# Final combine of a one-step hybrid backbone: the column weights of tiles 1 to 4 on GpSimd, the outputs issued from SyncE

## The chip, the cores and the metric

The kernel runs on one core of a Trainium2 chip. The metric is the device time of one execution in microseconds (us). A core has five engines that run their own instruction streams and meet only in semaphores: TensorE (PE in the profile; PEld is its weight load), VectorE (DVE), ScalarE (ACT), GpSimd (POOL) and SyncE (SP). Data moves between HBM and the on-chip memory (SBUF) by DMAs, which an engine's queue issues.

## The reference, cut to what matters

One layer of a backbone over 128 context tokens and 512 latent tokens, each of 1024 columns. A mixer (mLSTM heads and a Hyena long convolution) is followed by a mixture of 16 experts of which each token takes two. The end of the layer is what the change touches:

```
def rms_norm(x, g):
    y = xf * lax.rsqrt(jnp.mean(xf * xf, axis=-1, keepdims=True) + EPS)
    return (y * g).astype(x.dtype)
...
    act = jax.nn.silu(hg) * hu * gates[:, :, None]
    moe = jnp.einsum('tef,efd->td', act, p['w_down'])
...
    x = x + g2 * rms_norm(hier_moe(h, p), p['g_norm'][3])
```

So for each token: the two chosen experts' rows are weighted and added (y), y is scaled by one over the root of its mean square, multiplied column by column with g2 times the norm's gain, and added to x. The last two factors form one row of 1024 column weights, one for context tokens and one for latent tokens.

## The kernel before, in words

The 640 tokens are 5 tiles of 128 tokens (tile 0 is context, tiles 1 to 4 latent), a token per partition. All engines' programs are written out by hand, each in one function (`_(sp)`, `_(pool)`, `_(act)`, `_(dve)`, and TensorE's). The order on an engine is the order in its function; across engines it is set by semaphores. The helper `link` makes an instruction increment a semaphore and makes its engine wait for that increment before it goes on, so on VectorE, ScalarE and (where it is used) GpSimd each linked instruction ends before the next begins.

The expert stage goes over groups of 32 rows, sorted by expert. GpSimd gathers each group's rows with an indirect DMA, TensorE multiplies, and ScalarE stores each group's 32 result rows in the DRAM tensor `expert_output` (L851). SyncE loads the experts' weights. When the last rows are stored, ScalarE's `all_stored` (L871) lets GpSimd begin the final combine:

- GpSimd issues ten indirect DMAs (L545), two per tile, which gather for each token the rows of its two experts into `ypair[t]`.
- ScalarE multiplies the first of the two with its routing weight (`first_pick`, L876), and signals `comb_s`.
- VectorE adds the second, weighted (L1428, in `weigh(t)`), and signals `comb_v`; then it multiplies the sum with the column weights `gr2` into `fin[t]` (L1429). `gr2` has one row for context and one for latent tokens, broadcast to all partitions by two DMAs of SyncE much earlier (L428).
- ScalarE squares the sum with a running total over the columns (L883) and takes the root (L884); `comb_rs`.
- VectorE takes the reciprocal (L1437) and fuses: `fin[t]` times it plus `x2` (L1438), and signals `fin_ready`.
- GpSimd issues the store of tile t (L551) when `fin_ready` has reached t + 1, and waits for all stores at the end.

On VectorE the order is weigh(0), then for each t: weigh(t+1), reciprocal(t), fuse(t). On ScalarE: pick(0), then for each t: pick(t+1), square(t), root(t). All operands here are of 128 partitions by 1024 columns in fp32 and lie in SBUF.

Two further semaphores that the diff touches are not in the combine. `decay_ready` tells ScalarE that VectorE has edited `neg_decay` in the first stage (L905); `x2_copied` tells TensorE that VectorE has copied a half of `h2T` for the last tile of the output projection (L1270, L1837).

Of the kernel before, what the change touches and what calls it, by code (L numbers as in the profile page):

```python
# [9 lines left out]
ALU = mybir.AluOpType  # L10
# [3 lines left out]
P = 128  # L14
# [86 lines left out]
def emit(nc, a, stack):  # L101
# [166 lines left out]
    def rt(*shape):  # L268
# [24 lines left out]

    names = """ld_setup ld_mlp ld_w3 ld_hybias ld_dft ld_x ld_late ld_gate ld_state ld_rowctx ld_rowlat
        ld_x2 ld_route ld_gr2 rows_stored y_zeroed out_stored  all_stored
        ada_done ada_row ada_t mod_ready setup_t cols_ready cvec_ready mlp_done arg_ready hid_ready ones_ready x_sq x_rstd xn_ready decay_ready
        win_ready filt_done filt_read spec_read sq_ready sq_done lanes_read norm_done norm_sqrt norm_cols comb_done ab_ready modA_ready modB_ready
        xt_done xt_a xt_d hy_done taps_ready conv_a conv_d tp_done tp_read fw_done fe_read fo_read mul_done iv_done iv_read
        pack_t packT_ready qk_done qk_read kt_done x2_copied gate_done gate_read gt_done gt_read row_a row_ready m_ready
        qrow_ready qc_read dec_done vo_done vo_read consts_ready  # L300
        e_ready w_ready s_done p_ready kw_ready inter_done inter_read intra_done num_ready upd_done st_ready
        h_ready hsq hss hrs yml_ready yt_done yt_read wo_done wo_sq wo_ss wo_rs x2_sq x2_rs h2_ready h2t_done h2t_read
        lg_done rt_v rt_exp pos_done idx_done tiles_ready route_ready
        idx_taken xg_ready gu_done silu_ready act_ready at_t aT_d down_done y_a y_d
        comb_s comb_v comb_rs fin_ready act_chain dve_chain pool_chain""".split()
    S = {n: sem(n) for n in names}
    ld_max = [sem(f"ld_max{i}") for i in range(2)]
    h2_stored = [sem(f"h2_stored{i}") for i in range(2)]
# [65 lines left out]
    @block.sync  # L374
    def _(sp):
        sp.dma_start(ident, a["ident"]).then_inc(S["ld_setup"], 16)
        sp.dma_start(feat, a["features"]).then_inc(S["ld_mlp"], 16)
        sp.dma_start(w1sb, a["hy_f_w1"][0]).then_inc(S["ld_mlp"], 16)
        sp.dma_start(w2sb, a["hy_f_w2"][0]).then_inc(S["ld_mlp"], 16)
        sp.dma_start(b1col[:, 0:1], a["hy_f_b1"][0].rearrange("(n o) -> n o", o=1)).then_inc(S["ld_mlp"], 16)  # L380
        sp.dma_start(b1col[:, 1:2], a["hy_f_b2"][0].rearrange("(n o) -> n o", o=1)).then_inc(S["ld_mlp"], 16)
        sp.dma_start(w3e[0:FH, :], a["hy_f_w3"][0]).then_inc(S["ld_w3"], 16)
        sp.dma_start(w3e[FH:FH + 1, :], a["hy_f_b3"]).then_inc(S["ld_w3"], 16)
        sp.dma_start(consts, a["columns"]).then_inc(S["ld_w3"], 16)
        sp.dma_start(neg_decay, a["hy_decay"].rearrange("l o s c -> l (o s c)").broadcast_to((P, 4 * MW)))\
            .then_inc(S["ld_w3"], 16)
        for n, src in enumerate(chunks):
            if n >= 3:
                done, count = freed[n - 3]
                sp.wait_ge(S[done], count)  # L390
            piece = n in ADA_AT
            sp.dma_start(ada_slot[n % 3] if piece else slot[n % 3], src).then_inc(ring_full[n % 3], 16)
            if n == 1:
                sp.dma_start(dft_l.rearrange("p b h f -> p b (h f)"), a["dft_l"].rearrange("(b p) f -> p b f", p=P))\
                    .then_inc(S["ld_dft"], 16)
                sp.dma_start(dft_c.rearrange("p h t -> p (h t)"), a["dft_c"]).then_inc(S["ld_dft"], 16)
            if n == 4:
                sp.dma_start(x_raw[:, 0, :], xp_t).then_inc(S["ld_x"], 16)
                sp.dma_start(x_raw[:, 1:NT, :], xs_t).then_inc(S["ld_x"], 16)
            if n == 8:  # L400
                sp.wait_ge(S["ld_dft"], 32)
                sp.dma_start(idft_l.rearrange("p b h t -> p b (h t)"), a["idft_l"].rearrange("(b p) f -> p b f", p=P))\
                    .then_inc(S["ld_dft"], 16)

        def expert(e):

            srcs = (a["w_gate"][0, e].rearrange("(p k) f -> p k f", p=P), a["w_up"][0, e].rearrange("(p k) f -> p k f", p=P),
                    a["w_down"][0, e].rearrange("(k p) d -> p k d", p=P))
            for i, src in enumerate(srcs):
                shape = (FF // P, D) if i == 2 else (KD, FF)  # L410
                yield area(set_at[e % 3][i], *shape), src, w_full[e % 3][i]

        for i, (dst, src, full) in enumerate(expert(0)):

            done, count = freed[NCHUNK - 3 + i]
            sp.wait_ge(S[done], count)
            sp.dma_start(dst, src).then_inc(full, 16)
        sp.wait_ge(h2_stored[0], 16 * 3)
        sp.wait_ge(h2_stored[1], 16 * 2)
        sp.wait_ge(S["wo_done"], 2 * NT)  # L420
        for dst, src, full in expert(1):
            sp.dma_start(dst, src).then_inc(full, 16)
        sp.wait_ge(S["h2_ready"], NT)
        for dst, src, full in expert(2):
            sp.dma_start(dst, src).then_inc(full, 16)
        sp.wait_ge(S["tiles_ready"], 2)
        for g in range(2):
            sp.dma_start(gr2[:, g, :], row_dram[6 + g:7 + g, :].broadcast_to((P, D))).then_inc(S["ld_gr2"], 16)  # L428
        for e in range(3, NE):
            used = sp.value_load(tiles_i[0:1, 15 + e:16 + e], min_val=2, max_val=GROUPS + 1)  # L430
            for (dst, src, full), done in zip(expert(e), ("gu_done", "gu_done", "down_done")):
                sp.wait_ge(S[done], used)
                sp.dma_start(dst, src).then_inc(full, 16)

    @block.gpsimd
    def _(pool):
# [106 lines left out]
        for t in range(NT):  # L543
            for c in range(2):
                pool.indirect_dma_start(ypair[t][:, c, :], None, y_dram,  # L545
                                        bass.IndirectOffsetOnAxis(ap=slot_i[:, c, t:t + 1], axis=0))\
                    .then_inc(comb_gather[t], 16)
        for t in range(NT):
            pool.wait_ge(S["fin_ready"], t + 1)
            dst = a["out_p"][0] if t == 0 else a["out_s"][0, (t - 1) * P:t * P, :]  # L550
            pool.dma_start(dst, fin[t]).then_inc(S["out_stored"], 16)  # L551
        pool.wait_ge(S["out_stored"], 64 + 16 * NT)


    def tap(part, blk, j):
# [11 lines left out]
    def _(act):  # L567
# [14 lines left out]
        link(A(cpad[:, :, 0:2].rearrange("p k g -> p g k"), ps[:, 7, 0:16].rearrange("p (g k) -> p g k", g=2), ACT.Silu),  # L582
             "cvec_ready")
        for layer in range(2):
            act.wait_ge(S["arg_ready"], layer + 1)
            link(A((hid1, hid2)[layer][0:FH, :], ytmp, ACT.Sin), "hid_ready")
        junk = area(W1 + 5120, D)

# [9 lines left out]
            link(A(ada_rows[third], ps[:, ADA_BANK[third], :], ACT.Copy), "ada_row")  # L598

        act.wait_ge(S["ones_ready"], 5)  # L600
        act.wait_ge(S["decay_ready"], 1)

        def win(w):
            o, t, s = w // 10, (w % 10) // 2, w % 2
# [282 lines left out]
    def _(dve):  # L887
# [5 lines left out]
        for layer in range(2):  # L893
            dve.wait_ge(S["mlp_done"], layer + 1)
            b = 1 + 2 * layer
            link(TS(ytmp[:, CTX:TOK], ps[0:FH, b, :], b1col[:, layer:layer + 1], None, ALU.add))
            link(TS(ytmp[:, 0:CTX], ps[0:FH, b + 1, 0:CTX], b1col[:, layer:layer + 1], None, ALU.add))
            link(TS(qtmp, ytmp, 1.0 / (2.0 * np.pi), MAGIC, ALU.mult, ALU.add))
            link(TS(qtmp, qtmp, MAGIC, None, ALU.subtract))
            link(STT(ytmp, qtmp, -TWO_PI_HI, ytmp, ALU.mult, ALU.add))  # L900
            link(STT(ytmp, qtmp, -TWO_PI_LO, ytmp, ALU.mult, ALU.add))
            link(TS(ytmp, ytmp, PI, -PI, ALU.min, ALU.max), "arg_ready")
            if layer == 0:
                dve.wait_ge(S["ld_w3"], 64)
                link(STT(neg_decay, neg_decay, -1.0, neg_decay, ALU.mult, ALU.min), "decay_ready")  # L905
        link(dve.tensor_reduce(lane_pick, ident[:, 0:P:LANE], AX_X, ALU.add))
        link(dve.tensor_reduce(gate_fold, ident.rearrange("p (s c) -> p c s", c=LANE), AX_X, ALU.add))
        dve.wait_ge(S["ones_ready"], 5)
# [351 lines left out]
        for j in range(NT):  # L1260
            if j == 0:
                heads_sum(2)
                heads_squares(2)
                heads_norm(2)
                turn_heads(1)
            residual(j)
            if j == NT - 1:
                dve.wait_ge(S["h2t_done"], 2 * NT)
                dve.wait_ge(S["lg_done"], NT - 2)
                link(CP(h2T[:, j % 2, 4:8, :], ps[:, 6, :].rearrange("p (k t) -> p k t", t=P)), "x2_copied")  # L1270
            expert_rows(j)
            if j + 2 < NT:
                turn_heads(j + 2)
            if j + 3 < NT:
                heads_sum(j + 3)
                heads_squares(j + 3)
                heads_norm(j + 3)
# [147 lines left out]
        def weigh(t):  # L1425
            y0, y1 = ypair[t][:, 0, :], ypair[t][:, 1, :]
            dve.wait_ge(S["comb_s"], t + 1)
            link(STT(y0, y1, w12[:, 1, t:t + 1], y0, ALU.mult, ALU.add), "comb_v")  # L1428
            link(TT(fin[t], y0, gr2[:, min(t, 1), :], ALU.mult))  # L1429

        weigh(0)
        for t in range(NT):
# [2 lines left out]
            dve.wait_ge(S["comb_rs"], t + 1)  # L1435
            s = st1[:, 60 + t:61 + t]
            link(dve.reciprocal(s, s))  # L1437
            link(STT(fin[t], fin[t], s, x2[:, t, :], ALU.mult, ALU.add), "fin_ready")  # L1438

    @block.tensor  # L1440
    def _(pe):
# [391 lines left out]
        def logits(j):  # L1833
            t = out_tiles[j]
            w = wrt_lat if t else wrt_ctx
            if j == NT - 1:
                pe.wait_ge(S["x2_copied"], 1)  # L1837
            pe.wait_ge(S["h2t_read"], 2 * j + (1 if j == NT - 1 else 2))
            for k in range(KD):
                mm = M(ps[:, 7, 20 * t:20 * t + 20], h2T[:, j % 2, k, :], w[:, k, :], start=k == 0, stop=k == KD - 1)  # L1840
# [130 lines left out]
```

## Time and profile before

| | us |
|---|---|
| median of 3 runs | 931.18 (931.09 to 931.54) |
| the profiled execution, its own time | 929.58 |
| its span, first to last instruction | 927.8 |
| PE busy | 819.1 (88%) |
| DVE busy | 409.9 (44%) |
| ACT busy | 269.5 (29%) |
| POOL busy | 108.3 (12%) |

The profile records one execution. Busy time is what an engine spent in instructions of its own; shares are of the span. The chain is the work that ended last, followed back from the last instruction by what released each step. In a timeline each line is one instruction or a merged run of them: start, length, engine, line of the kernel, operation, what it writes and reads, and in brackets how long the engine had been idle before it and what ended that. GpSimd's spans are rough, and a DMA's issue on an engine is not its transfer.

### The profile page before, as it was taken

To read this page: it belongs to the slowest core of one execution; us is meant where nothing else is said; L and a number is where in the kernel's file an instruction comes from. 1 tells how busy PE (TensorE), PEld (TensorE's weight loads), DVE (VectorE), ACT (ScalarE), POOL (GpSimd) and SP (SyncE) were. 2 spreads that over 40 slices of the span, in tenths; PEclk is the share of its full clock that TensorE was granted. 3 is DMA by queue.
4 is the path that set the end of the run, shared out by engine and by line. 5 is a ranking of instruction groups with operands and counts; after the bars stand their busy time and mean duration, and the time that the engine had idled before them with its cause. 6 is when DMAs were issued, how large, how long until landed. Compare 5 with 4: busy or idle time off the path is not lost.

```text
span 927.8 us, 17180 instructions
## 1 busy us (share of the span) xinstructions
PE 819.1 (88%) x6827; PEld 445.4 (48%) x6827; DVE 409.9 (44%) x799; ACT 269.5 (29%) x539; POOL 108.3 (12%) x210
## 2 busy tenths in 40 slices
PE   3789989999999999999998999369999999999900
PEld 1223355555455456655664455335555555555500
DVE  5345541221384293375453774733333333333335
ACT  1367331211111110327222233113333333333332
POOL 3000000000001000000001000022222222222140
PEclk9899899999999999999999999579999999999965
DMA  8996010421602602023107203899999999996162
GB/s 255 413 386 242 0 35 1 182 103 78 242 31 77 197 3 91 23 72 133 24 1 267 96 24 113 330 415 423 416 416 421 416 421 421 415 419 258 40 237 113
DMA packets 40202, 191.40 MB, mean 206 GB/s; under 512 B 4417, under 2 KB 4713, under 8 KB 32530
## 3 DMA queue, kind: packets, MB, share of 16 engines
q1 hardware_dynamic: 28426, 152.50, 40.9%
q0 software_dynamic: 9168, 31.61, 10.0%
q10 hardware_dynamic: 2552, 6.50, 1.9%
q8 instruction: 42, 0.69, 0.3%
q14 instruction: 14, 0.11, 0.0%
HBM read 174.14 MB, written 16.44 MB: 205 GB/s over the span
## 4 chain that ended last, share of the span: by engine, by line
PE 81%; DVE 6%; DMA 5%; ACT 4%; issue 2%; SPq 1%; POOL 0%; DVEq 0%; ACTq 0%; POOLq 0%
PE banks L1905 19%; PE banks L1579 15%; PE banks L1916 9%; PE banks L1809 4%; PE banks L1580 4%; PE banks L1819 4%; PE banks L1540 3%; PE banks L1620 3%; PE banks L1715 3%; DMA arena<-in_w_ada 3%; PE banks L1724 2%; PE banks L1472 2%; ACT arena L752 2%; PE banks L1518 2%; PE banks L1672 1%
## 5 line engine op out<-in xcount | busy, mean ns | idle before, releaser
L1905 PE MATMUL banks<-arena 128*32 128x256 f32 x3072 | 177.1, 383 | 5.0 <-DVE arena L1394 5.0
L1579 PE MATMUL banks<-arena 128*128 128x512 f32 x320 | 164.2, 595 | 2.6 <-ACT arena L705 1.6
L1905 PEld LDWEIGHTS banks<-arena 128*32 128x32 f32 x3072 | 96.1, 110 | 68.9 <-issue 6.6
L1580 PEld LDWEIGHTS banks<-arena 128*128 128x128 f32 x320 | 60.8, 190 | 76.5 <-issue 76.5
L1394 DVE STREAM_TRANSPOSE arena<-arena 128x256 f32<-128x256 f32 x49 | 32.3, 660 | 139.2 <-PE banks L1905 135.7
L1916 PE MATMUL banks<-arena 128*32 128x256 f32 x1536 | 91.7, 379 | 1.0 <-DVE arena L1418 1.0
L1916 PEld LDWEIGHTS banks<-arena 128*32 128x32 f32 x1536 | 50.0, 110 | 33.8 <-DVE arena L1418 1.2
L1580 PE MATMUL banks<-arena 128*128 128x128 f32 x320 | 61.5, 274 | 0.0
L1401 DVE COPY arena<-banks 32x256 f32<-32x256 f32 x98 | 41.4, 422 | 40.4 <-PE banks L1916 39.7
L845 ACT ACTIVATE arena<-banks 32x256 f32<-32x256 f32 x98 | 36.8, 375 | 71.4 <-PE banks L1916 70.9
L1579 PEld LDWEIGHTS banks<-arena 128*128 128x128 f32 x320 | 48.5, 192 | 6.1 <-issue 4.9
L1003 DVE SCALAR_TENSOR_TENSOR arena<-banks,arena 128x504 f32<-128x504 f32 x12 | 8.9, 743 | 89.4 <-ACT arena L682 89.4
L530 POOL DMA_INDIRECT arena<-expert_input,arena x47 | 46.4, 986 | 12.5 <-issue 12.5
L864 ACT ACTIVATE arena<-banks 128x128 f32<-128x128 f32 x48 | 13.4, 278 | 101.4 <-PE banks L1905 101.4
L1724 PE MATMUL banks<-arena 128*128 128x512 f32 x80 | 36.1, 594 | 3.5 <-ACT arena L744 3.4
L861 ACT ACT_TABLE_LOAD x24 | 30.8, 1283 | 28.8 <-DVE arena L1401 12.5
L1809 PE MATMUL banks<-arena 128*128 128x512 f32 x80 | 36.8, 616 | 2.5 <-ACT arena L744 2.5
L1819 PE MATMUL banks<-arena 128*128 128x512 f32 x80 | 35.5, 597 | 1.7 <-DVE arena L1225 1.7
L1715 PE MATMUL banks<-arena 128*128 128x512 f32 x80 | 36.6, 618 | 0.0
L681 ACT ACTIVATE arena<-banks,arena 128x512 f32<-128x512 f32 x12 | 8.3, 689 | 94.4 <-PE banks L1580 94.4
L1472 PE MATMUL banks<-arena 128*32 128x512 f32 x192 | 26.3, 675 | 9.1 <-DMA arena<-in_w_ada 9.1
L1540 PE MATMUL banks<-arena 128*128 128x512 f32 x64 | 30.6, 626 | 1.4 <-DVE arena L917 1.4
(375 smaller groups left out, 992.1 us busy)
## 6 DMA issues: line engine op xcount, KB each, us to landing
arena<-in_w_gate SPq DMA_DIRECT2D x16, 2048.0 KB, 22.4
arena<-in_w_up SPq DMA_DIRECT2D x16, 2048.0 KB
arena<-in_w_down SPq DMA_DIRECT2D x16, 2048.0 KB
arena<-in_w_ada SPq DMA_DIRECT2D x12, 2048.0 KB, 15.0
arena<-in_w_in SPq DMA_DIRECT2D x7, 2048.0 KB, 7.8
expert_output<-arena ACTq DMA_DIRECT2D x49, 128.0 KB
expert_output<-arena POOLq DMA_DIRECT2D x1, 4096.0 KB, 20.4
arena<-in_w_out SPq DMA_DIRECT2D x2, 2048.0 KB, 8.0
```

Source lines behind the costliest of these rows:

```text
L530: pool.indirect_dma_start(xr[n], None, h2_quarters, bass.IndirectOffsetOnAxis(ap=idx_now[n], axis=0))\
L1401: ins = dve.tensor_copy(ysb[n][:, l * 256:(l + 1) * 256], ps[l * LANE:(l + 1) * LANE, 5, 0:256])
L1472: mm = M(ps[32 * lane:32 * lane + 32, ADA_BANK[third], :], cpad[:, k, :], w[:, half, lane * CH:(lane + 1) * CH], start=k == 0, stop=k == K ...
L1540: mm = M(ps[:, b, :], dft_l[:, tb, part, f:f + P], ab[:, part, 1 + tb, :], start=i == 0, stop=i == 1)
L1579: M(ps[:, b, :], lhs, hT[:, k, CTX:TOK], start=k == 0, stop=k == KD - 1)
L1580: mm = M(ps[:, b + 1, 0:CTX], lhs, hT[:, k, 0:CTX], start=k == 0, stop=k == KD - 1)
L1715: mm = M(ps[:, 1 + n % 4, :], hT[:, k, n * P:(n + 1) * P], w[:, k, :], start=k == 0, stop=k == KD - 1)
L1724: mm = M(ps[:, 1, :], hT[:, k, t * P:(t + 1) * P], w[:, k, :], start=k == 0, stop=k == KD - 1)
L1809: M(ps[:, 1 + 2 * (j % 2) + c, :], part1t[:, k, t * P:(t + 1) * P], w[:, NB + k, :], start=k == 0, stop=False)
L1819: mm = M(ps[:, 1 + 2 * (j % 2) + c, :], ymlT[:, k, t * P:(t + 1) * P], w[:, k, :], start=False, stop=k == NB - 1)
L1905: mm = M(ps[q * LANE:(q + 1) * LANE, 2, 0:2 * P].rearrange("p (g f) -> p g f", g=2), xg[:, k, :], gate_up[e % 3][:, :, k, q * P:(q + 1) * ...
L1916: mm = M(ps[l * LANE:(l + 1) * LANE, 5, 0:256], aT[:, q * LANE:(q + 1) * LANE], downs[e % 3][:, q, l * 256:(l + 1) * 256], start=q == 0, s ...
```

## The change

The column weights of tiles 1 to 4 are multiplied by GpSimd, behind its ten gathers, each when the tile's `comb_v` has come; VectorE multiplies tile 0's alone and waits for `gain_done` before it fuses a later tile. The five stores are issued by SyncE behind its weight loads, and SyncE waits for their landing, under a semaphore of their own (`y_final`). The two semaphores `decay_ready` and `x2_copied` are dropped: their signals now count on `arg_ready` and `x2_sq`, with the counts that are waited for moved accordingly.

```
     @block.sync, at its end:
+        for t in range(NT):
+            sp.wait_ge(S["fin_ready"], t + 1)
+            dst = a["out_p"][0] if t == 0 else a["out_s"][0, (t - 1) * P:t * P, :]
+            sp.dma_start(dst, fin[t]).then_inc(S["y_final"], 16)
+        sp.wait_ge(S["y_final"], 16 * NT)

     @block.gpsimd, behind the ten gathers:
-        for t in range(NT):
-            pool.wait_ge(S["fin_ready"], t + 1)
-            dst = a["out_p"][0] if t == 0 else a["out_s"][0, (t - 1) * P:t * P, :]
-            pool.dma_start(dst, fin[t]).then_inc(S["out_stored"], 16)
-        pool.wait_ge(S["out_stored"], 64 + 16 * NT)
+        pool.wait_ge(S["ld_gr2"], 32)
+        for t in range(1, NT):
+            pool.wait_ge(S["comb_v"], t + 1)
+            pool.tensor_tensor(fin[t], ypair[t][:, 0, :], gr2[:, 1, :], ALU.mult).then_inc(S["gain_done"], 1)

     @block.scalar:
         for layer in range(2):
-            act.wait_ge(S["arg_ready"], layer + 1)
+            act.wait_ge(S["arg_ready"], 1 + 2 * layer)
...
-        act.wait_ge(S["decay_ready"], 1)
+        act.wait_ge(S["arg_ready"], 2)

     @block.vector:
-                link(STT(neg_decay, neg_decay, -1.0, neg_decay, ALU.mult, ALU.min), "decay_ready")
+                link(STT(neg_decay, neg_decay, -1.0, neg_decay, ALU.mult, ALU.min), "arg_ready")
...
-                link(CP(h2T[:, j % 2, 4:8, :], ps[:, 6, :].rearrange("p (k t) -> p k t", t=P)), "x2_copied")
+                link(CP(h2T[:, j % 2, 4:8, :], ps[:, 6, :].rearrange("p (k t) -> p k t", t=P)), "x2_sq")
...
             link(STT(y0, y1, w12[:, 1, t:t + 1], y0, ALU.mult, ALU.add), "comb_v")
-            link(TT(fin[t], y0, gr2[:, min(t, 1), :], ALU.mult))
+            if t == 0:
+                link(TT(fin[t], y0, gr2[:, 0, :], ALU.mult))
...
             link(dve.reciprocal(s, s))
+            if t:
+                dve.wait_ge(S["gain_done"], t)
             link(STT(fin[t], fin[t], s, x2[:, t, :], ALU.mult, ALU.add), "fin_ready")

     @block.tensor:
-                pe.wait_ge(S["x2_copied"], 1)
+                pe.wait_ge(S["x2_sq"], 2 * NT + 1)
```

## Rows read from the trace of the kernel before

**Rows 1.** The page: the chain that ended last, share of the span by engine.
```profile
PE 81%; DVE 6%; DMA 5%; ACT 4%; issue 2%; SPq 1%; POOL 0%; DVEq 0%; ACTq 0%; POOLq 0%
```

**Rows 2.** Busy time of each engine in stretches; last columns clock, DMA share, GB/s.
```profile
891.00:904.00 13.00, 0.00 (x0) 0.00 (x0) 7.23 (x7) 7.34 (x9) 8.28 (x9) 0.50 0.97 362
904.00:917.00 13.00, 0.00 (x0) 0.00 (x0) 12.55 (x14) 6.95 (x12) 1.82 (x4) 0.50 0.34 138
```

**Rows 3.** The chain that ended last, 880 to 928 us: start, length, what.
```profile
885.37 1.94 DMA expert_output<-arena
...
891.55 6.04 DMA arena<-expert_output,arena
...
901.72 0.17 DVE arena L1437
...
917.31 0.53 POOL out_s L551
```

**Rows 4.** Timeline of VectorE in the final combine.
```profile
895.63 1.28 DVE L1428 SCALAR_TENSOR_TENSOR arena<-arena 128x1024 f32<-128x1024 f32 x1 [10.80 <-ACT arena L876]
...
898.93 1.28 DVE L1428 SCALAR_TENSOR_TENSOR arena<-arena 128x1024 f32<-128x1024 f32 x1 [0.76 <-ACT arena L876]
900.25 1.23 DVE L1429 TENSOR_TENSOR arena<-arena 128x1024 f32<-128x1024 f32 x1
...
901.91 1.29 DVE L1438 SCALAR_TENSOR_TENSOR arena<-arena 128x1024 f32<-128x1024 f32 x1
903.24 1.28 DVE L1428 SCALAR_TENSOR_TENSOR arena<-arena 128x1024 f32<-128x1024 f32 x1
...
907.34 1.28 DVE L1428 SCALAR_TENSOR_TENSOR arena<-arena 128x1024 f32<-128x1024 f32 x1
...
915.73 1.28 DVE L1438 SCALAR_TENSOR_TENSOR arena<-arena 128x1024 f32<-128x1024 f32 x1
```

**Rows 5.** Timeline of ScalarE in the final combine.
```profile
901.65 1.15 ACT L876 ACTIVATE arena<-arena 128x1024 f32<-128x1024 f32 x1
...
907.04 1.15 ACT L876 ACTIVATE arena<-arena 128x1024 f32<-128x1024 f32 x1
...
912.82 1.06 ACT L883 ACTIVATE arena<-arena 128x1024 f32<-128x1024 f32 x1 [2.62 <-DVE arena L1428]
```

**Rows 6.** Timeline of GpSimd in the final combine, then the landing of its stores.
```profile
895.29 0.94 POOL L545 DMA_INDIRECT arena<-expert_output,arena  x1 [0.30 <-issue]
896.53 1.20 POOL L545 DMA_INDIRECT arena<-expert_output,arena  x1 [0.30 <-issue]
...
899.29 1.74 POOL L545 DMA_INDIRECT arena<-expert_output,arena  x1 [0.30 <-issue]
...
out_s<-arena POOLq DMA_DIRECT2D x4, 512.0 KB, 2.9
```

**Rows 7.** GpSimd's groups by shape, and the spread of its one-column multiplications.
```profile
L438 POOL MEMSET arena<- 128x256 f32 x1 | 0.3, 311 | 0.3 <-POOLq L1959 0.3
L439 POOL MEMSET arena<- 128x128 f32 x1 | 0.2, 205 | 0.1
...
L529 POOL TENSOR_TENSOR arena<-arena x47: 188/193/194, 612.3 to 869.0; 128x1 f32<-128x1 f32 x47
```

**Rows 8.** Timeline around the routing's first gathers: VectorE and GpSimd.
```profile
602.70 0.83 DVE L1348 TENSOR_TENSOR arena<-arena 128x640 f32<-128x640 f32 x1
603.16 1.28 POOL L520 DMA_INDIRECT arena<-expert_input,arena  x1 [14.79 <-issue]
...
604.75 0.98 POOL L520 DMA_INDIRECT arena<-expert_input,arena  x1 [0.30 <-issue]
...
611.22 0.63 DVE L1394 STREAM_TRANSPOSE arena<-arena 128x256 f32<-128x256 f32 x1 [3.53 <-DMA arena<-expert_input,arena]
612.04 0.18 POOL L527 COPY arena<-arena 128x1 int32 x1 [6.31 <-DVE arena L1394]
```

**Rows 9.** SyncE's queue from 800 us on, its last issue.
```profile
824.84 0.38 SPq L433 DMA_DIRECT2D arena<-in_w_down  x1
```

More of the change, by code:

```diff
@@ L295, in emit @@
         ld_x2 ld_route ld_gr2 rows_stored y_zeroed out_stored  all_stored
-        ada_done ada_row ada_t mod_ready setup_t cols_ready cvec_ready mlp_done arg_ready hid_ready ones_ready x_sq x_rstd xn_ready decay_ready
+        ada_done ada_row ada_t mod_ready setup_t cols_ready cvec_ready mlp_done arg_ready hid_ready ones_ready x_sq x_rstd xn_ready
         win_ready filt_done filt_read spec_read sq_ready sq_done lanes_read norm_done norm_sqrt norm_cols comb_done ab_ready modA_ready modB_ready
         xt_done xt_a xt_d hy_done taps_ready conv_a conv_d tp_done tp_read fw_done fe_read fo_read mul_done iv_done iv_read
-        pack_t packT_ready qk_done qk_read kt_done x2_copied gate_done gate_read gt_done gt_read row_a row_ready m_ready
+        pack_t packT_ready qk_done qk_read kt_done gate_done gate_read gt_done gt_read row_a row_ready m_ready
         qrow_ready qc_read dec_done vo_done vo_read consts_ready
@@ L304, in emit @@
         idx_taken xg_ready gu_done silu_ready act_ready at_t aT_d down_done y_a y_d
-        comb_s comb_v comb_rs fin_ready act_chain dve_chain pool_chain""".split()
+        comb_s comb_v comb_rs gain_done fin_ready y_final act_chain dve_chain pool_chain""".split()
     S = {n: sem(n) for n in names}
```

## The prediction

> **What bounds the kernel now.** I read the page first (span, shares, the chain that ended last), then a table of windows over the end, then the chain in the last 45 us, then VectorE, ScalarE and GpSimd one after another there. The whole span hangs on TensorE: 81% of the chain is PE [rows 1]. But the change touches nothing that TensorE waits for; it alters what happens once the last expert's rows are stored. From 891 us on TensorE does nothing, and the windows show two different regimes: from 891 to 904 the DMA engines are full (share 0.97) and VectorE is busy 7.23 of 13 us; from 904 to 917 VectorE is busy 12.55 of 13 us and the DMA share is 0.34 [rows 2]. So the gathers bound the first stretch and VectorE the second. The chain says the same: gather landing at 897.6, ScalarE on tile 0 with a table load, and from 901.72 only VectorE up to 917.03, then the last store's issue [rows 3].
>
> In that second stretch a tile costs VectorE: weighing 1.28, column weights 1.23, reciprocal 0.17, final fuse 1.29, and four gaps of some 0.03: 4.10 us, which is also the distance from 903.24 to 907.34 [rows 3, 4]. Tile t+1 is weighed and multiplied before tile t is finished. ScalarE is not late from tile 2 on: the first picks of tiles 2, 3 and 4 start at 901.65, 904.34 and 907.04 right behind its own previous instruction, so those rows had landed, and its square of tile 4 waits 2.62 us for VectorE [rows 5].
>
> **The change, part by part.** Times are against this execution (span 927.8, its own time 929.58: 1.78 lie around the span; it is 1.60 below the median 931.18); I add the difference to the median.
>
> *Four multiplications leave VectorE.* 4 x 1.23 plus four gaps of 0.03: 5.0 us less work on the engine that sets the end. Not all could be had even if GpSimd were free to run beside it. Tile 0's reciprocal starts only at 901.72, behind ScalarE's root, which a table load delays [rows 3]: the multiplication of tile 1 (900.25) stood in front of that wait, so its going gives nothing. What remains is tiles 2 to 4.
>
> *Four multiplications go to GpSimd.* Each waits for the weighing of its tile and for nothing else; GpSimd's gathers are all issued before, the last ends at 899.29 + 1.74 = 901.03 [rows 6]. Behind the waiting instructions on GpSimd stands only the next of them, as the stores have left that queue. No 128x1024 multiplication on GpSimd is in the trace. The nearest rows are memsets of 128x256 (0.311 us) and 128x128 (0.205), which gives 0.83 ns a column for one stream, and a multiplication of one column at 0.193 [rows 7]. One stream in all gives 0.19 + 0.85 = 1.04 us; both inputs one after another 0.19 + 1.70 = 1.9; both inputs and the output one after another 0.19 + 2.55 = 2.74. Ends: 1.04 and 2.74. I take 2.3, between the two upper ones: a multiplication needs both inputs read, and how far the output lies beside that no row tells. The Trainium skill (GPSIMD Engine Reference, Performance versus the Vector engine) has a two-input add over 2048 columns at 4497 ns on GpSimd; half of that is an estimate of 2.25 us, which would take 0.2 us off the sum below. No row here has it.
>
> *Do the two engines run side by side?* This decides the sign, and rows of before bear on it. An indirect DMA on GpSimd (it reads an index column) takes 0.94 us at the end of the kernel and 0.98 at its routing. Of these twelve three take longer, and just these three start inside a VectorE instruction that has two inputs in SBUF: at 896.53 with 0.38 of it left (1.20, so 0.26 more), at 899.29 with 0.92 left (1.74, 0.80 more), at 603.16 with 0.37 left (1.28, 0.30 more). The excess is the rest of the VectorE instruction less some 0.1. One that starts while VectorE is idle (604.75) keeps 0.98, one that starts ahead of its instruction (895.29, with VectorE from 895.63) 0.94 [rows 4, 6, 8]. So a GpSimd instruction that reads SBUF is held until a two-input VectorE instruction ends. Weighing, column weights and final fuse are all of that form. I take it that the exclusion holds the other way too, for the whole instruction: GpSimd in possession holds VectorE.
>
> The Trainium skill (SBUF — State Buffer, Who interferes with whom) states this both ways: a VectorE instruction with two SBUF inputs contends with a GpSimd instruction that reads SBUF, and whoever starts first holds the pair of ports for its whole length. The trace agrees for GpSimd as the loser; no row here shows VectorE as the loser, as GpSimd reads only single columns today.
>
> *The sum with exclusion.* The handover from VectorE to GpSimd by semaphore is 0.19 (transpose ends 611.85, copy starts 612.04) [rows 8].
> - GpSimd takes tile 1 at about 901.15 (free at 901.03) and holds to 903.45. The final fuse of tile 0, which could start at 901.91, starts at 903.5: +1.6. Tile 2 is weighed by 906.11 instead of 904.52.
> - From there each tile costs 0.19 + 2.3 (GpSimd) + 0.05 + 1.29 (final fuse) + 0.04 + 1.28 (weighing) = 5.15 instead of 4.10: +1.05 for tile 3 and for tile 4. If VectorE wins the race for the port (its fuse would start 0.04 + 0.17 + 0.04 behind the weighing, GpSimd at 0.19), only the order changes, not the sum.
> - Last stretch, from tile 4 weighed: 0.19 + 2.3 + 0.05 + 1.29 + 0.04 + 0.17 + 0.03 + 1.28 = 5.35 instead of 1.23 + 0.17 + 1.29 + 0.17 + 1.28 with gaps = 4.30: +1.05.
> Together 1.6 + 3 x 1.05 = +4.75. The reciprocals lie under GpSimd's time. The multiplication of tile t has to be done before the fuse of tile t, a whole period later, so the added wait itself holds nothing, except for tile 4, where it is inside the sum. ScalarE's picks are as before or later, so the gathers don't come back as a wait.
>
> *The stores go to SyncE.* Its queue is empty: the last weight load was issued at 824.84 [rows 9]. Five issues at the pace of the tiles, 0.4 each, hold nobody. Only the last counts. Today: VectorE ends 917.03, issue at 917.31, landing 2.9 after: 3.2 us [rows 3, 4, 6]. From a hardware queue: the 128 KB store on ScalarE's queue lands 1.94 after issue [rows 3]; at 362 GB/s [rows 2] 128 KB are 0.36 and 512 KB 1.45, so 1.94 - 0.36 + 1.45 = 3.03, and a handover of 0.1. That is 3.1: -0.1. Bounds: -0.8 (the 0.53 of generating on GpSimd and the handover of 0.28 both go) and +0.3 (the handover stays, and 0.1 more for the issue). What follows the landing (920.2 to 927.8, no row of any engine) I keep as it is.
>
> *Semaphores renamed.* ScalarE's second sine waits for count 3 of a signal that reaches it at the moment at which count 2 came before (the decay edit stood ahead of it on VectorE already); the decay wait behind it is then met; TensorE waits for the 11th signal instead of the 1st of another name, from the same copy. The number of semaphores stays. Cost nothing, as each wait ends with the same instruction; were one late, it would cost some 0.05 us of sequencer time.
>
> Forecast: 4.75 - 0.1 = +4.65; 931.18 + 4.65 = 935.8.
>
> **The rivals.**
> *A. No exclusion: the engines run side by side* (the other side). For it: no VectorE row is longer for anything that GpSimd did, and an index read is not a stream. Against it: three delayed starts out of three. Then tile 0's fuse stays at 901.91, tile 2 is weighed by 904.52, the fuse of tile 1 follows at 904.75, tile 3 is weighed by 907.36, the fuse of tile 2 at 907.60, tile 4 weighed by 910.21, and GpSimd multiplies it from 910.35 to 912.65, with the last fuse 912.7 to 913.95. 3.1 earlier than 917.03, and 0.1 for the store: 928.0. The last 2.3 us would be GpSimd's own.
> *B. Exclusion on one side only:* GpSimd waits for VectorE, VectorE never for GpSimd. It is what the rows literally show. The time then depends on who is in front at each tile. Always GpSimd (it gets into the gap at 908.4 and at 911.24): tile 4 multiplied by 913.5, last fuse to 914.9, -2.1. Always VectorE: tile 2 multiplied from 906.05 to 908.35, its fuse 0.8 late, tile 3 from 909.7, tile 4 from 913.35 to 915.65, last fuse to 917.0, 0. In the middle -1.0, and -0.1 for the store: 930.1.
> *C. Exclusion, but a cheap multiplication* of 1.04 us (all streams at once): the sum falls by 4 x 1.26, to -0.4: 930.8. The point from which exclusion is a loss is 4 x (2.3 - g) = 4.65, g = 1.14 us.
> *D. The work does not reach GpSimd cheaply:* a first large call could have to change code there. The 47 one-column multiplications between indirect DMAs take 188 to 194 ns, the slowest no more than 6 ns off the fastest [rows 7], so I leave this without a chance of its own.
>
> **How the numbers follow.** Forecast 0.62, A 0.23, B 0.08, C 0.07. The forecast's own range, goes from g = 1.9 (4.65 - 1.6 = +3.05, 934.2) to g = 2.74 (4.65 + 1.76 = +6.4, 937.6), with the store's bounds 933.5 to 938.0. The range has to reach into A, whose time is 927.6 to 928.4 for the same values of g: I take 927.6 to 937.3, which leaves out the store's best bound in A, and of the forecast a g above 2.65. The measurement tells about 0.2% (1.9 us) from no change: slower is the forecast, 0.62; faster is A and a small part of B (0.01), 0.24; same is C and the rest of B, 0.14.
>
> **What would show it.** In VectorE's timeline behind 901: its own instructions at 1.28 or longer than that by what GpSimd holds, or idle in front of the fuse; the distance of two weighings 5.15 (forecast), 4.1 or below (A, B, C). GpSimd's multiplication, four rows: 2.3 if alone, and with a start inside a VectorE instruction longer by its rest. Fuse of tile 0 at 903.5 or 901.91. Last fuse ending at 921.8 (forecast), 913.95 (A) or 914.9 to 917.0 (B). The last store's landing 3.1 behind it, and 7.6 from there to the end of the span. I am wrong if VectorE's fuse runs at 1.29 while GpSimd multiplies, or if a multiplication takes under 1.14 us.

## The result, and where the time went

The changed kernel takes 927.76 us (median of 20 runs) against 931.26 of the kernel before: ratio 0.9964, 95% interval 0.9946 to 0.9982, or 1.7 to 5.0 us faster. Forecast was 935.8, slower. The time lies at rival A's (928.0), but A's mechanism did not happen: the two engines do exclude each other, as the forecast had it, and the gain came from a part of the kernel that the prediction left alone.

The profiled execution shows little of this in its span:

```profile
span 929.3 us, 17185 instructions
```

It is 1.5 us longer than that of before. That is the expert stage of this one execution, which ends 4.2 us later. The ratio above, and the spans of the changed kernel's runs, which go from 921.9 to 929.7, leave out executions that ran slow (937.6 and 1300.0 us of this kernel). So I measure every kernel below from the moment at which the expert stage is over. It is ScalarE's one-column instruction that gives `all_stored` (before: L871, starts at 887.33):

```profile
887.33 0.20 ACT L871 ACTIVATE arena<-arena 128x1 f32<-128x1 f32 x1 [2.61 <-DMA expert_output<-arena]
```
and in the changed kernel:
```profile
891.56 0.20 ACT L875 ACTIVATE arena<-arena 128x1 f32<-128x1 f32 x1 [2.60 <-DMA expert_output<-arena]
```

I call the time from its start to the end of the last fuse the *combine*, and from there to the end of the span the *tail*. Before: the last fuse is done at 917.01 [rows 4], so combine 29.7 and tail 10.8. Changed: 924.82, so combine 33.3 and tail 4.5. The combine lost 3.6 us, the tail gave 6.3.

**The combine.** The timeline of VectorE and GpSimd in the changed kernel, which answers to [rows 4, 6]:

```profile
903.34 1.99 POOL L550 DMA_INDIRECT arena<-expert_output,arena  x1 [0.30 <-issue]
...
905.35 2.36 POOL L556 TENSOR_TENSOR arena<-arena 128x1024 f32<-128x1024 f32 x1
...
906.21 2.59 DVE L1445 SCALAR_TENSOR_TENSOR arena<-arena 128x1024 f32<-128x1024 f32 x1
...
908.84 1.29 DVE L1432 SCALAR_TENSOR_TENSOR arena<-arena 128x1024 f32<-128x1024 f32 x1
...
910.20 2.35 POOL L556 TENSOR_TENSOR arena<-arena 128x1024 f32<-128x1024 f32 x1 [2.49 <-DVE arena L1432]
...
910.36 3.28 DVE L1445 SCALAR_TENSOR_TENSOR arena<-arena 128x1024 f32<-128x1024 f32 x1
...
913.67 1.28 DVE L1432 SCALAR_TENSOR_TENSOR arena<-arena 128x1024 f32<-128x1024 f32 x1
...
919.86 2.35 POOL L556 TENSOR_TENSOR arena<-arena 128x1024 f32<-128x1024 f32 x1 [2.48 <-DVE arena L1432]
...
923.53 1.29 DVE L1445 SCALAR_TENSOR_TENSOR arena<-arena 128x1024 f32<-128x1024 f32 x1
```

The reader is to see the fuse of tile 1: it starts 0.16 us behind GpSimd's multiplication of tile 2 and takes 3.28 instead of 1.28. Its own multiplication (tile 1) had been done since 907.71, so no semaphore holds it; it ends 1.09 behind the end of GpSimd's (912.55). The last fuse, beside which GpSimd does nothing, takes 1.29. Weighings, which fall where GpSimd waits for them, keep 1.28. VectorE counts as busy while it is held: in the window table it has 16.43 of 17 us, the same 0.97 as in [rows 2], with less work in them:

```profile
908.00:925.00 17.00, 0.00 (x0) 0.00 (x0) 16.43 (x12) 7.20 (x14) 7.04 (x3) 0.50 0.33 134
```

**The tail.** The instructions that close each engine's program, a *drain* among them, carry one source line, L97, the `with` statement around the kernel's body. These are instructions of the engines' queues (`POOLq`, `DVEq`), which don't stand in the engines' timelines, which is why the end of the trace looked empty. Before:

```profile
L97 DVEq DRAIN  x1: 17/17/17, 917.3 to 917.3; - x1
L97 POOLq COMPARE_BRANCH  x1: 38/38/38, 920.2 to 920.2; - x1
L97 POOLq DRAIN  x1: 7173/7173/7173, 920.4 to 920.4; - x1
L97 SPq EVENT_SEMAPHORE  x1: 17/17/17, 927.7 to 927.7; - x1
```
and the changed kernel:
```profile
L97 POOLq DRAIN  x1: 9255/9255/9255, 919.8 to 919.8; - x1
L97 DVEq DRAIN  x1: 17/17/17, 925.1 to 925.1; - x1
L97 SPq COMPARE_BRANCH  x1: 33/33/33, 927.5 to 927.5; - x1
L97 SPq DRAIN  x1: 7/7/7, 927.6 to 927.6; - x1
L97 SPq EVENT_SEMAPHORE  x1: 17/17/17, 929.2 to 929.2; - x1
```

The columns are engine, operation, shortest/median/longest in ns, and first and last start. Before, GpSimd waited for the landing of its stores (920.2), and only then did it begin a drain of 7.17 us, and every other engine met it at 927.7. In the changed kernel the drain is recorded from 919.8, when the last multiplication is given to the engine; that ends at 922.21 and the drain at 929.1, 6.9 later. SyncE is ready at 927.6. So the drain still sets the end, by 1.5 us, but most of it now lies beside VectorE's work and the last store.

The stores themselves (against 2.9 in [rows 6]):

```profile
out_s<-arena SPq DMA_DIRECT2D x4, 512.0 KB, 2.6
```

### The profile page after: what moved, and what is told of

Same layout as the page of the kernel before. It is cut to its first block, busy times and chain, and to the rows that moved or that the text cites. A ratio compares the mean times of both kernels' runs of the same rounds, so it can differ in the third digit from the quotient of the medians.

```text
span 929.3 us, 17185 instructions
## 1 busy us (share of the span) xinstructions
PE 822.0 (88%) x6827; PEld 446.0 (48%) x6827; DVE 412.3 (44%) x795; ACT 268.8 (29%) x539; POOL 114.8 (12%) x209
## 3 DMA queue, kind: packets, MB, share of 16 engines
q0 software_dynamic: 8448, 28.99, 9.3%
## 4 chain that ended last, share of the span: by engine, by line
PE 81%; DVE 6%; DMA 5%; ACT 4%; issue 1%; SPq 1%; POOL 0%; DVEq 0%; ACTq 0%; POOLq 0%
PE banks L1912 19%; PE banks L1586 15%; PE banks L1923 9%; PE banks L1587 4%; PE banks L1826 4%; PE banks L1816 4%; PE banks L1547 3%; PE banks L1627 3%; PE banks L1722 3%; DMA arena<-in_w_ada 3%; PE banks L1731 3%; PE banks L1479 2%; ACT arena L756 2%; PE banks L1525 1%; PE banks L1679 1%; DVE arena L1445 1%
```

## The experiments

My theory after the result (T): GpSimd's closing drain needs some 7 us behind its last work, and the gain is that GpSimd's last work now comes earlier. Rivals: the long drain belongs to stores that GpSimd itself has just issued (R1); the gain lies outside the combine (R2). All kernels below are built on the changed one, so they have its semaphores. Combine and tail are read from each profile as above; the ratio is to the kernel before, with its 95% interval.

| kernel | combine | tail | closing drain of GpSimd | ratio |
|---|---|---|---|---|
| before | 29.7 | 10.8 | 7.17 | 1 |
| changed | 33.3 | 4.5 | ends 6.9 behind its last work | 0.9964 (0.9946 to 0.9982) |
| e1 stores from SyncE only | 29.6 | 3.1 | over at 908.0 | 0.9910 (0.9886 to 0.9934) |
| e2 multiplications only | 32.9 | 10.8 | 7.17 | 1.0038 (1.0015 to 1.0061) |
| e3 wait moved to SyncE | 29.7 | 8.3 | ends 7.2 behind its last issue | 0.9963 (0.9941 to 0.9984) |
| e4 as e1, GpSimd waits | 29.6 | 9.9 | 6.85 | 1.0000 (0.9974 to 1.0025) |
| e5 memset | 26.2 | 4.9 | ends 6.9 behind its last work | one execution |
| e6 copy | 28.1 | 4.5 | ends 6.9 behind its last work | one execution |
| e7 two tiles | 31.2 | 3.1 | over at 917.0 | 0.9943 (0.9924 to 0.9963) |
| e8 as e1, last tile in halves | 29.9 | 2.6 | over at 909.5 | 0.9908 (0.9879 to 0.9937) |
| e9 as e4, early drain | 29.5 | 3.1 | 0.05 | 0.9941 (0.9907 to 0.9975) |
| e10 stores on GpSimd, early drain | 29.6 | 4.0 | 0.46 | 0.9946 (0.9914 to 0.9978) |
| e11 changed, early drain | 33.1 | 3.1 | ends 0.9 behind its last work | 0.9958 (0.9929 to 0.9987) |
| e12 as e9, memset behind the wait | 29.9 | 3.3 | 0.05 | one execution |

In every kernel with a ratio, combine plus tail moved against before by what the ratio's interval allows: -2.7 us for the change, -7.8 for e1, +3.3 for e2, -2.6 for e3, -1.0 for e4. So none of these differences needs a share from the stages in front of the combine.

**e1, the stores alone.** GpSimd's multiplications go back to VectorE:

```
-        pool.wait_ge(S["ld_gr2"], 32)
-        for t in range(1, NT): ...tensor_tensor(fin[t], ...)      # @block.gpsimd
-            if t == 0:
-                link(TT(fin[t], y0, gr2[:, 0, :], ALU.mult))
+            link(TT(fin[t], y0, gr2[:, min(t, 1), :], ALU.mult))
-            if t:
-                dve.wait_ge(S["gain_done"], t)
```


> One part alone: the stores from SyncE as in the changed kernel, all five multiplications on VectorE as before; GpSimd ends with its gathers. Theory T: GpSimd's closing drain ends some 7 us behind its last work, and the kernel cannot end sooner; before, it began at 920.4 behind the wait for the stores' landing and ended at 927.6; in the changed kernel it ended 6.9 us behind the last multiplication. Then here, with GpSimd done some 16 us before the last fuse, the combine (from all_stored to the end of the last fuse) is 29.7 us as before and the tail (from there to the end of the span) 0.1 + 2.6 + 0.3 = 3.0 instead of 10.8: 7.7 us faster than before, ratio 0.992. Rival R1: the long drain belongs to stores that GpSimd issued itself; the same numbers here. Rival R2: the gain lies outside the combine, in the expert stage; tail above 9 us, ratio 0.998 to 1.000.

Measured as expected: tail 3.1, 0.9910. GpSimd's drain in e1:

```profile
L97 POOLq DRAIN  x1: 21174/21174/21174, 886.8 to 886.8; - x1
...
L97 SPq DRAIN  x1: 7/7/7, 918.9 to 918.9; - x1
```

It stands in the queue from 886.8, waits out the gathers (the last is issued by 900.15) and ends at 908.0, eleven us before SyncE is ready. The stores' part of the change alone is worth 8 us, and the tail has it; R2 is out.

**e2, the multiplications alone.** The stores go back to GpSimd, each behind the next tile's multiplication, with GpSimd's wait for them:

```
+        for t in range(1, NT + 1):      # @block.gpsimd; SyncE's stores are gone
+            if t < NT: ...wait comb_v, tensor_tensor(fin[t], ...)
+            pool.wait_ge(S["fin_ready"], t)
+            pool.dma_start(dst, fin[t - 1]).then_inc(S["y_final"], 16)
+        pool.wait_ge(S["y_final"], 16 * NT)
```


> The other part alone: column weights of tiles 1 to 4 on GpSimd, the stores on GpSimd too, each behind the next tile's multiplication, and GpSimd waits for their landing. Theory T: combine 33.3 us as in the changed kernel (port exclusion, a fuse of 3.28 us behind each start of GpSimd), tail 10.8 as before: 3.6 us slower than before, ratio 1.004. If the multiplication itself brought the gain of the change: faster than before by 3 us.

Slower: combine 32.9, tail as before, 1.0038, which is +3.5 us (1.4 to 5.7). So the part that the change is mostly made of is a loss by itself. The combine's 3.3 us are what the held fuses cost: 2.58 for the first and 3.28 for the next three, as in the changed kernel.

**e3, one wait moved.** As before, but SyncE waits for the stores' landing:

```
-        pool.wait_ge(S["out_stored"], 64 + 16 * NT)
+        sp.wait_ge(S["y_final"], 16 * NT)      # @block.sync, stores count on y_final
```


> Kernel before with one wait moved: GpSimd issues the stores as before, but SyncE waits for their landing, so GpSimd may end right behind its last issue. Theory T (the drain counts from GpSimd's last instruction): it ends about 7 us behind 917.84, tail 0.8 + 7.1 = 7.9 instead of 10.8, ratio 0.997. Rival R1 (the drain closes the software stores, so it counts from their landing): tail 10.8, ratio 1.000.

```profile
919.94 0.53 POOL L552 DMA_DIRECT2D out_s<-arena  x1 [0.98 <-DVE arena L1438]
...
L97 POOLq DRAIN  x1: 7735/7735/7735, 919.9 to 919.9; - x1
...
L97 SPq DRAIN  x1: 7/7/7, 923.0 to 923.0; - x1
```

The last issue ends at 920.47, the drain at 927.65: 7.2 behind the issue, as long as before's 7.17, which began when all had landed. So waiting for the landing, which SyncE saw at 922.8, is no part of it. Tail 8.3, expected 7.9.

**e4, stores from SyncE, but GpSimd waits for them.**

```
+        pool.wait_ge(S["y_final"], 16 * NT)      # end of @block.gpsimd in e1
```


> As e1, but GpSimd waits at its end for the stores that SyncE issued. Theory T: the drain begins only at the landing and takes 7.2 us: tail 0.1 + 2.6 + 0.2 + 7.2 = 10.1 us, ratio 0.999. Rival R1 (a long drain needs stores of GpSimd's own just before): tail 3 to 4 us, ratio 0.992.

```profile
897.38 1.98 POOL L550 DMA_INDIRECT arena<-expert_output,arena  x1 [0.30 <-issue]
...
L97 POOLq DRAIN  x1: 6847/6847/6847, 918.1 to 918.1; - x1
```

GpSimd has issued nothing for 19 us and its drain still takes 6.85. So R1 is out: the long drain needs no stores of GpSimd's own. The gain of e1 is gone with one wait: tail 9.9, ratio 1.0000 (0.9974 to 1.0025). The 0.9 us of tail that are left are the store, waited for 2.7 us behind the last fuse instead of 3.2, and a drain that is 0.33 shorter. What the renamed semaphores are worth in the stages ahead, the times bound only by that interval, some 2.4 us either way.

**e9, the same with a drain of its own behind the gathers.**

```
+        pool.drain()
         pool.wait_ge(S["y_final"], 16 * NT)
```


> As e4 (stores from SyncE, GpSimd waits for their landing, then ends) with one more drain of GpSimd's own right behind its gathers. If the long drain closes what the software DMAs left open, the early one takes 7 us beside VectorE's work and the closing one is short: tail about 3 to 4 us, ratio 0.992. If a drain of GpSimd costs 7 us whenever it comes, the tail stays 9.7, ratio 1.000.

```profile
L97 POOLq DRAIN  x1: 47/47/47, 922.5 to 922.5; - x1
```

The closing drain is 0.05 us now, and the early one ends at 911.6, 11 us before it. So my theory needed mending: the 7 us are not a price of ending, they are a backlog that one drain clears and that can be cleared early. The time agrees within its interval (0.9941, where 0.992 was expected).

**e10, stores on GpSimd, early drain.** The stores count on `y_final`, otherwise the end of GpSimd's program is that of before:

```
+        pool.drain()
         for t in range(NT):
             pool.wait_ge(S["fin_ready"], t + 1)
```

> Stores issued and awaited by GpSimd as before, with a drain of its own behind the gathers. If a drain closes the software DMAs since the last drain, the five stores make it long again: tail 10.8, ratio 1.000. If only the first drain after the loop of gathers is long, or its length grows with the count of software DMAs since the last one (66 before, 5 now), it is short: tail about 4, ratio 0.993.

```profile
L97 POOLq DRAIN  x1: 458/458/458, 921.3 to 921.3; - x1
```

Five stores issued by GpSimd since the last drain cost 0.46 us, not 7. As that is more than the 0.05 of e9, it is not only a program's first drain that costs time. The expectation's count of 66 software DMAs (those that GpSimd issues; the profile calls their queue `software_dynamic`) is wrong: before's issue table gives 59 indirect and 44 plain ones on GpSimd, 98 without the five stores. The early drain held the first two stores (out_p is issued at 910.41), which cost nothing.

**e12, a memset behind the early drain and the wait:**

```
         pool.wait_ge(S["y_final"], 16 * NT)      # e9
+        link(pool.memset(gbias, 0.0))
```


> As e9 (early drain, stores from SyncE, GpSimd waits for their landing, closing drain 0.05 us), with one small memset on GpSimd between that wait and its end. If any work since the last drain makes it long: tail 3.1 + 0.2 + 7 = about 10. If only software DMAs do: tail 3.1 + 0.3 = 3.4, closing drain under 0.3.

Closing drain 0.05, tail 3.3: a small memset does not bring the backlog back. Nor do large instructions: the drain of the changed kernel, behind four multiplications, is as long as e4's behind none (6.9 and 6.85). With 0, 5, 98 and 103 software DMAs since the last drain it takes 0.05, 0.46, 6.85 and 7.17 us.

**e11, the changed kernel with an early drain** in front of the wait for `all_stored`, where GpSimd is idle for 17.4 us:

```
+        pool.drain()
         pool.wait_ge(S["all_stored"], 1)
```


> The changed kernel with a drain of GpSimd's own in front of its wait for all_stored, where it sits idle for 17.4 us. If the closing drain (which ends 6.9 us behind the last multiplication) sets the changed kernel's end and only closes software DMAs since the last one, it has ten gathers left, takes 1 us and is over when the last store lands: combine 33.3 us as in the changed kernel, tail 3.1 instead of 4.5, 1.4 us faster than the changed kernel, ratio to before about 0.995. If the drain did not set the end: tail 4.5.

```profile
916.46 2.35 POOL L557 TENSOR_TENSOR arena<-arena 128x1024 f32<-128x1024 f32 x1 [2.48 <-DVE arena L1433]
...
L97 POOLq DRAIN  x1: 3272/3272/3272, 916.4 to 916.4; - x1
...
L97 SPq DRAIN  x1: 7/7/7, 924.2 to 924.2; - x1
...
L547 POOLq DRAIN  x1: 7242/7242/7242, 870.2 to 870.2; - x1
```

The early drain is done where nobody waits: its 7.24 us begin under GpSimd's last expert gather, and it ends at 877.4, 6.0 behind that and 11 before `all_stored`. The closing drain has ten gathers to clear and ends 0.9 behind the last multiplication (918.81); tail 3.1. Against the changed kernel the ratio's interval can't show 1.4 us; the profile does.

**e7, two tiles on GpSimd** (1 and 2; VectorE multiplies 0, 3 and 4): on GpSimd `range(1, 3)` in place of `range(1, NT)`.

> The changed kernel with GpSimd multiplying tiles 1 and 2 only, VectorE tiles 0, 3 and 4. Theory T: collisions cost 1.3 us at the first fuse and 0.73 at tile 2, less 1.2 where nothing is multiplied ahead; combine between 31 and 32 us; GpSimd's last work ends 10 us sooner than in the changed kernel, so its drain is over before the last store lands and the tail is 3.0 instead of 4.5. Against before -5.7 us, ratio 0.994; between the stores alone (-8) and the change (-3.3). If the drain did not set the changed kernel's end, the tail would stay 4.5.

Combine 31.2 and tail 3.1. As GpSimd ends 10 us earlier, its drain is over first, and the collisions left are two. The first costs 0.6 us and not the 1.3 of the expectation: GpSimd's first multiplication starts at 902.94, 1.54 ahead of the fuse (904.48), where it had 0.86 in the changed kernel.

**e5 and e6, what collides.** GpSimd's multiplication is replaced; both kernels leave out the column weights of tiles 1 to 4:

```
-            pool.tensor_tensor(fin[t], ypair[t][:, 0, :], gr2[:, 1, :], ALU.mult)
+            pool.memset(fin[t], 1.0)                                                # e5
+            pool.tensor_copy(fin[t], ypair[t][:, 0, :])                             # e6
```


> The changed kernel with GpSimd's four multiplications replaced by memsets of the same tiles to 1.0: the column weights of tiles 1 to 4 are left out, GpSimd only writes. In the changed kernel each fuse that starts 0.16 us behind a GpSimd multiplication takes 3.28 instead of 1.28. Port exclusion through the read side: the fuses beside a memset take 1.28, distance of two weighings 2.9 us. Exclusion by any GpSimd instruction: fuse of 1.28 plus the memset's length (some 1 us) less 0.35, so about 2. If the long fuse were only a hidden wait for gain_done, its length would follow the memset's end too.

> The changed kernel with GpSimd copying the sum instead of multiplying it: the column weights of tiles 1 to 4 are left out, one input in place of two. Exclusion through the read side: the copy takes about 1 us, and the fuse 0.35 less than 1.28 plus its length, about 2. If only two-input instructions of GpSimd collide: fuse 1.28.

GpSimd's instruction and VectorE's fuse by source line, first e5, then e6:

```profile
L556 POOL MEMSET arena<- x4: 951/952/956, 903.0 to 912.9; 128x1024 f32 x4
L1445 DVE SCALAR_TENSOR_TENSOR arena<-arena x5: 1284/1284/1285, 904.6 to 914.7; 128x1024 f32<-128x1024 f32 x5
```
```profile
L556 POOL COPY arena<-arena x4: 1036/1037/1038, 903.5 to 914.8; 128x1024 f32<-128x1024 f32 x4
L1445 DVE SCALAR_TENSOR_TENSOR arena<-arena x5: 1284/1942/1946, 905.1 to 917.1; 128x1024 f32<-128x1024 f32 x5
```

Three of the five fuses start 0.17 or 0.18 us behind a GpSimd instruction in both. Beside a memset of 0.95 us they take 1.28, so writing doesn't hold VectorE; beside a copy of 1.04 us they take 1.94, 0.66 more. The collision is with GpSimd's reading, one input being enough. The wait for `gain_done` stands in front of the fuse in both, so a hidden wait is not what makes it long.

**e8, the best version.** e1 with tile 4 fused and stored in two halves of 512 columns:

```
+            for half in ((slice(0, CH), slice(CH, D)) if t == NT - 1 else (slice(0, D),)):
+                link(STT(fin[t][:, half], fin[t][:, half], s, x2[:, t, half], ALU.mult, ALU.add), "fin_ready")
```


> As e1 (stores from SyncE, multiplications on VectorE, GpSimd ends with its gathers), and tile 4 is fused and stored in two halves of 512 columns. The end of e1 is now the last store's 2.6 us and what is in front of it. The first half's store begins 0.7 us sooner and overlaps the second half's fuse; the second moves 256 KB instead of 512: landing 0.6 us sooner, less 0.1 for one more instruction. Tail 2.5 instead of 3.1, combine 29.7: 0.5 us faster than e1, against before ratio 0.990 to 0.992. If each store has a fixed cost that the second one repeats, no gain over e1.

Tail 2.6 instead of 3.1, combine 0.3 longer (29.86 against 29.55) with one more instruction. The times (922.52, and 922.93 for e1) don't tell the two apart. Both beat the kernel before by 8 us, and by their ratios to it the changed one by 5.

## Why the prediction was wrong

- *GpSimd's multiplication*: taken as 2.3, bounds 1.04 and 2.74; measured 2.35. The estimate of 2.25, half of the figure in the Trainium skill (GPSIMD Engine Reference, Performance versus the Vector engine), was 0.1 short, and the range from memset rows held it.
- *Exclusion*: right, in both directions. The Trainium skill (SBUF — State Buffer, Who interferes with whom) has it that a two-input VectorE instruction contends with a GpSimd instruction that reads and not with one that only writes; e5 (1.28) and e6 (1.94) agree. From before's trace only GpSimd as the loser could be read, and that VectorE would be held too was an assumption, which came true. One reading was incomplete: not just three but four indirect DMAs start inside a two-input VectorE instruction. The fourth starts 0.14 before that instruction's end and takes 0.95, which the prediction's "rest less some 0.1" fits:

```profile
896.95 1.22 DVE L1429 TENSOR_TENSOR arena<-arena 128x1024 f32<-128x1024 f32 x1
...
898.03 0.95 POOL L545 DMA_INDIRECT arena<-expert_output,arena  x1 [0.30 <-issue]
```

- *The sum of the combine*: +4.75 forecast, +3.6 measured. Each term was a little large: 1.3 at the first fuse instead of 1.6 (the multiplication began right behind the last gather at 905.35, 0.86 ahead of the fuse, and the fuse ends 1.09 behind it, 0.2 less than its own 1.29), 0.73 a tile instead of 1.05 (period 4.83: handover 0.07 instead of 0.19, and 1.09 instead of 1.34 from the end of the multiplication to the end of the fuse).
- *The store*: -0.1 forecast; measured -0.5, within the bounds. SyncE's wait for the landing is over 2.7 behind the last fuse (924.82 to 927.5); GpSimd's was 3.2 (917.01 to 920.2).
- *What follows the landing: this step failed.* The prediction says that the stretch from 920.2 to 927.8 has "no row of any engine" and keeps it as it is. It had a row, GpSimd's drain of 7.17 us behind its wait for the stores. The change takes both the stores and the wait off GpSimd, and with them the reason why this drain stood behind everything. From the landing to the end of the span there are 1.8 us now (927.5 to 929.3) instead of 7.6. That is 5.8 of the tail's 6.3 us; with it the forecast's sum would have been 4.75 - 0.1 - 5.8, 1.2 us faster, and with the measured terms 3.6 - 0.5 - 5.8 = -2.7, inside the interval of 1.7 to 5.0. The range held 927.76 only just, and for the wrong reason: it reached there for rival A.
- *Rivals*: A's time, not its mechanism (fuses at 3.28 beside a multiplication are what the prediction itself named as the test). B and C are out by the same rows. D is out: the first large multiplication took 2.36, the others 2.35.

## What to carry to other kernels

Read the end of the trace as closely as its middle: ask for the queue instructions that close each engine's program, and name who is last at the closing barrier. If a kernel has issued many DMAs from GpSimd, let GpSimd be done early, or drain it once where it is idle: here either took 7 us off the tail. Elementwise work that reads SBUF is not free on GpSimd beside VectorE instructions with two SBUF inputs: here 5.0 us of work left VectorE and the stage became 3.6 us longer.

## What was unexpected of the hardware

- A drain on GpSimd takes the longer, the more DMAs have been issued from it since its last drain: 0.05 us with none (e9), 0.46 with five stores (e10), 0.9 behind the last work with ten gathers (e11), 6.0 behind the last gather with 88 DMAs (e11's early one), 6.85 with 98 (e4), 7.17 with 103 (before). Right behind the ten gathers the same 98 take 7.6 to 7.9 (e1, e8, and the early drains of e9, e10 and e12); why, no run shows. Landings are not waited for (e3).
- No run was made to tell whether it goes by the count of DMAs or by their packets. By count these rows give 0.07 to 0.08 us a DMA. By packets, of which the software queue has 8448 for the 98 and 720 more with the five stores, they give 0.80 ns for the 98 and 0.57 for the five stores, so the count fits better.
- It can be paid once, anywhere: the early drain of e11 lay in idle time, and the closing one was short.
- A held VectorE instruction is shown as one long busy instruction (3.28 instead of 1.28), not as idle time. VectorE's busy time rose from 409.9 to 412.3 us though four multiplications had left it.
